# Fifth up-projection chunk's halo on VectorE, last two chunks' transposes among the down products

### Which function is being tuned?

```python
def conv_glu_mlp(h, w_up, conv_w, conv_b, w_down):
    T = h.shape[1]
    u = h @ w_up                                  # 1024 -> 2 * 2816
    u_pad = jnp.pad(u, ((0, 0), (CONV_WIDTH - 1, 0), (0, 0)))      # CONV_WIDTH = 3
    w = conv_w.astype(u.dtype)
    u = sum(w[i] * u_pad[:, i:i + T] for i in range(CONV_WIDTH)) + conv_b.astype(u.dtype)
    a, g = jnp.split(u, 2, axis=-1)
    return (jax.nn.silu(g) * a) @ w_down          # 2816 -> 1024

x = x + nsa_mixer(rmsnorm(x))                     # the attention part, not touched here
x = x + conv_glu_mlp(rmsnorm(x), ...)
out = rmsnorm(x)
```

### What was edited?

VectorE multiplies the halo of chunks 3 and 4, sixteen weight tiles instead of eight; the second accumulator lies where `v` of the attention was. TensorE sums it ahead of down product 5; the transposes of chunk 4 stand ahead of down product 7 (before: in the middle of chunk 5), those of chunk 5 ahead of down product 9 (before: 2). VectorE's queue has a new order of tiles, taps and SiLUs, and ScalarE's copies of the last two chunks are reordered to match. The weight queue (sync engine) waits for VectorE, too, before it overwrites one of the sixteen tiles.

```diff
--- before.py
+++ after.py
@@ -90,8 +90,7 @@
 BROWS = BRANCHES * HROWS
 BIASES = 4
 
-DVE_CHUNK = 3
-DVE_TILES = {0: (0, 3), 1: (3, 6), 2: (6, 8)}
+DVE_CHUNKS = (3, 4)
 WARM = 12
 
 HALO_PLACE = SPAIRS
@@ -105,6 +104,7 @@
 SPLIT_RING = 3
 
 LAST_DOWN = 3
+LATE_SUM = 5
 
 
 LATE_C2, LATE_PARTS, LATE_KEYS, LATE_FIRST, LATE_LAST, LATE_HALF = 4, 2 * SPLIT_RING, 4, 4, 1, 2
@@ -124,7 +124,8 @@
     return N_UP + sum(CHUNK_BLOCKS[:c]) * SIDES + k * w // D, k * w % D
 
 
-N_HALO = up_tile(DVE_CHUNK, 0)[0]
+N_HALO = up_tile(DVE_CHUNKS[0], 0)[0]
+HALO_TILES = len(DVE_CHUNKS) * KT
 
 
 def last_up_tile(c):
@@ -246,6 +247,7 @@
         kT = [sb(f"kT{b}", [P, PAIRS, T]) for b in range(BRANCHES)]
         bias = sb("bias", [P, BIASES, T])
         assert place[0] - late_keys == LATE_KEYS * D * 4
+        v_off = place[0]
         v = sb("v", [P, TB, BRANCHES * KV])
         kc_g, vc = sb("kc_g", [P, PAIRS, NC]), sb("vc", [P, HD])
         gate_tok, gates, gates_h = sb("gate_tok", [P, 2, GATES]), sb("gates", [P, UNITS, 3]), sb("gates_h", [BROWS, HEADS, 3])
@@ -305,7 +307,8 @@
         uT = late_sb("uT", [P, 2, SIDES, CHUNK, Q])
         conv, th = late_sb("conv", [P, 2, SIDES, CHUNK, OWN]), late_sb("th", [P, 2, CHUNK, OWN])
         fgain = late_sb("fgain", [P, DH])
-        acc = late_sb("acc", [P, HALO, CHUNK * P * SIDES])
+
+        acc = [late_sb("acc", [P, HALO, CHUNK * P * SIDES]), at(v_off, "acc_second", [P, HALO, CHUNK * P * SIDES])]
 
         late_p = place[0]
         wh, wl = sb("wh", [P, SPLIT_RING, D], F32R), sb("wl", [P, SPLIT_RING, D], F32R)
@@ -454,7 +457,7 @@
                     wait_low(sp, split_index(before))
                 elif before is not None:
                     wait_used(sp, before)
-                    if N_HALO <= before < N_HALO + KT:
+                    if N_HALO <= before < N_HALO + HALO_TILES:
 
                         sp.wait_ge(halo_mult, HALO * (before - N_HALO + 1))
                 elif s == RING:
@@ -744,7 +747,7 @@
             act.wait_ge(x1_done, 2)
             a.activation(sq1h[:, :], x1h[:, :], ACT.Square, accum_out=sumsq[:, TB + 3:TB + 4]).then_inc(x1_squared, 1)
 
-            def u_copy(c):
+            def u_own(c):
 
                 w = CHUNK_BLOCKS[c] * P
                 wait_used(act, last_up_tile(c))
@@ -753,8 +756,12 @@
                 if c >= 2:
                     act.wait_ge(uT_ready, c - 1)
                 a.activation(u_tok[:, c % 2, 0:w], bank[c % 2][:, 0:w], ACT.Identity, scale=u_factor[:, 0:1]).then_inc(u_copied, 1)
-                if c == DVE_CHUNK:
-                    act.wait_ge(halo_summed, 1)
+
+            def u_halo(c):
+
+                w = CHUNK_BLOCKS[c] * P
+                if c in DVE_CHUNKS:
+                    act.wait_ge(halo_summed, DVE_CHUNKS.index(c) + 1)
                 a.activation(uh_tok[:, c % 2, 0:w // 2], bank[2 + c % 2][:, 0:w // 2], ACT.Identity, scale=u_factor[:, 1:2]).then_inc(uh_copied, 1)
 
             def gate_silu(c):
@@ -770,13 +777,22 @@
                     act.wait_ge(conv_done, convs(c - 2))
                 copy(uT[:, c % 2, :, 0:n, HALO:Q], tr[0][:, 0:n * P].rearrange("p (b s t) -> p s b t", b=n, s=SIDES)).then_inc(uT_done, 1)
 
-            for c in range(CHUNKS + 1):
-                if c < CHUNKS:
-                    u_copy(c)
+            for c in range(CHUNKS - 2):
+                u_own(c)
+                u_halo(c)
                 if c:
                     gate_silu(c - 1)
-                if c < CHUNKS:
-                    channels_first(c)
+                channels_first(c)
+
+            u_own(CHUNKS - 2)
+            gate_silu(CHUNKS - 3)
+            u_own(CHUNKS - 1)
+            u_halo(CHUNKS - 2)
+            u_halo(CHUNKS - 1)
+            channels_first(CHUNKS - 2)
+            gate_silu(CHUNKS - 2)
+            channels_first(CHUNKS - 1)
+            gate_silu(CHUNKS - 1)
             act.wait_ge(x1_squared, 1)
             for z in range(2):
                 act.wait_ge(x2_done, z + 1)
@@ -1040,26 +1056,42 @@
             def halo_tiles(first, end):
 
 
-                for k in range(first, end):
-                    tile = slots[slot_of(N_HALO + k)[0]]
-                    wait_tile(dve, N_HALO + k)
+                for n in range(first, end):
+                    i, k = divmod(n, KT)
+                    tile = slots[slot_of(N_HALO + n)[0]]
+                    wait_tile(dve, N_HALO + n)
                     for t in range(HALO):
                         if k == 0:
-                            v_.tensor_scalar(acc[:, t, :], tile[:, :], hT2h[:, k, t:t + 1], 1.0, ALU.mult, ALU.mult).then_inc(halo_mult, 1)
+                            v_.tensor_scalar(acc[i][:, t, :], tile[:, :], hT2h[:, k, t:t + 1], 1.0, ALU.mult, ALU.mult).then_inc(halo_mult, 1)
                         else:
-                            dve.wait_ge(halo_mult, HALO * (k - 1) + t + 1)
-                            v_.scalar_tensor_tensor(acc[:, t, :], tile[:, :], hT2h[:, k, t:t + 1], acc[:, t, :], ALU.mult, ALU.add).then_inc(halo_mult, 1)
+                            dve.wait_ge(halo_mult, HALO * (n - 1) + t + 1)
+                            v_.scalar_tensor_tensor(acc[i][:, t, :], tile[:, :], hT2h[:, k, t:t + 1], acc[i][:, t, :], ALU.mult, ALU.add).then_inc(halo_mult, 1)
 
             dve.wait_ge(hT2_done, 2)
             dve.wait_ge(vec_in, 16)
-            for c in range(CHUNKS + 1):
-                if c:
-                    silu(c - 1)
-                if c in DVE_TILES:
-                    halo_tiles(*DVE_TILES[c])
-                if c < CHUNKS:
-                    conv_halo(c)
-                    conv_end(c)
+            halo_tiles(0, 4)
+            conv_halo(0)
+            conv_end(0)
+            halo_tiles(4, 6)
+            silu(0)
+            halo_tiles(6, 7)
+            conv_halo(1)
+            conv_end(1)
+            halo_tiles(7, 10)
+            silu(1)
+            conv_halo(2)
+            conv_end(2)
+            halo_tiles(10, 12)
+            silu(2)
+            conv_halo(3)
+            conv_end(3)
+            halo_tiles(12, 13)
+            silu(3)
+            halo_tiles(13, HALO_TILES)
+            for c in (CHUNKS - 2, CHUNKS - 1):
+                conv_halo(c)
+                conv_end(c)
+                silu(c)
             wait_used(dve, N_END - LAST_DOWN - 1)
             v_.tensor_tensor(x1[:, :], sc[0][:, :], x1[:, :], ALU.add).then_inc(y_added, 1)
             dve.wait_ge(y_added, 1)
@@ -1403,13 +1435,13 @@
                     m = t_.transpose(tr[1][:, b * P:(b + 1) * P], uh_tok[:, c % 2, b * P:(b + 1) * P], ident[:, :])
                 m.then_inc(uT_ready, 1)
 
-            def sum_halo():
-
-
-                pe.wait_ge(halo_mult, HALO * KT)
+            def sum_halo(i):
+
+
+                pe.wait_ge(halo_mult, HALO * KT * (i + 1))
                 for t in range(HALO):
                     for q in range(4):
-                        m = t_.matmul(bank[2 + DVE_CHUNK % 2][HTOK * q:HTOK * q + HTOK, 0:DQ], pick[:, t, :], acc[:, t, DQ * q:DQ * q + DQ],
+                        m = t_.matmul(bank[2 + DVE_CHUNKS[i] % 2][HTOK * q:HTOK * q + HTOK, 0:DQ], pick[:, t, :], acc[i][:, t, DQ * q:DQ * q + DQ],
                                       start=(t == 0), stop=(t == HALO - 1))
                 m.then_inc(halo_summed, 1)
 
@@ -1427,13 +1459,13 @@
                     wait_tile(pe, up_tile(c, k)[0])
                     for z in range(SIDES):
                         m = t_.matmul(bank[c % 2][OWN * z:OWN * z + OWN, 0:w], hT2[:, k, :], side(k, z), start=(k == 0), stop=(k == KT - 1))
-                    if c == DVE_CHUNK:
+                    if c in DVE_CHUNKS:
                         m.then_inc(whole, 1)
                     if k == 3 and c == 0:
                         halo_channels()
-                    elif k == 1 and c == DVE_CHUNK + 1:
-                        sum_halo()
-                    elif k == 3:
+                    elif k == 1 and c == DVE_CHUNKS[0] + 1:
+                        sum_halo(0)
+                    elif k == 3 and c < CHUNKS - 1:
                         channels(c - 1)
                     if k == 5 and c == 0:
                         pe.wait_ge(rows_made, 6)
@@ -1442,7 +1474,7 @@
                         t_.matmul(sc[1][:, DQ + 1:DQ + 2], quarters[:, :], sumsq[:, TB + 3:TB + 4], start=True, stop=True).then_inc(rows_ready, 1)
                 if c == 0:
                     pe.wait_ge(hT2_done, 2)
-                for k in range(KT if c != DVE_CHUNK else 0):
+                for k in range(KT if c not in DVE_CHUNKS else 0):
                     for q in range(4):
                         n, col = up_tile(c, k)
                         m = t_.matmul(bank[2 + c % 2][HTOK * q:HTOK * q + HTOK, 0:w // 2], hT2h[:, k, :],
@@ -1450,7 +1482,11 @@
                     if k == KT - 1 or up_tile(c, k)[0] != up_tile(c, k + 1)[0]:
                         m.then_inc(whole, 1)
             for f in range(FT):
-                if f == 2:
+                if f == LATE_SUM:
```

(4 more changed lines are left out.)

### What did one profiled run look like?

One profiled execution on the slowest core, in us unless ns is written; L12 is line 12 of the kernel. 1 busy time (PEld: TensorE's weight loads), 2 busy tenths in 40 slices (PEclk: granted clock), 3 DMA queues, 4 the chain that ended last, 5 costly groups with the idle time before them and its releaser, 6 DMA issues.

```text
span 232.4 us, 3949 instructions; the slowest of 8 cores (228.9 to 232.4 us)
## 1 busy us (share of the span) xinstructions
PE 223.6 (96%) x1552; PEld 136.2 (59%) x1552; DVE 121.0 (52%) x282; ACT 69.1 (30%) x138; POOL 70.6 (30%) x116
## 2 busy tenths in 40 slices
PE   8599999999999999999999999999999999999992
PEld 8478854588887677678886534353434333553341
DVE  5385600596965614442558302182669897566012
ACT  3277301288431745552213101002030311221001
POOL 3001200809980224654000000060509294153000
PEclk9979999999999999999999999999999999999997
DMA  6989997799962092069999999999999999994001
GB/s 135 241 248 286 285 335 272 179 305 322 338 230 90 1 353 100 0 193 269 314 322 348 333 327 378 280 313 307 353 327 341 339 319 326 304 340 178 0 0 45
DMA packets 17586, 57.94 MB, mean 249 GB/s; under 512 B 2080, under 2 KB 2720, under 8 KB 17568
## 3 DMA queue, kind: packets, MB, share of 16 engines
q1 hardware_dynamic: 16704, 56.50, 75.2%
q10 hardware_dynamic: 864, 1.20, 1.8%
HBM read 57.43 MB, written 0.26 MB: 248 GB/s over the span
## 4 chain that ended last, share of the span: by engine, by line
PE 62%; issue 16%; POOL 12%; DMA 4%; DVE 3%; ACT 1%; SPq 1%; POOLq 0%; DVEq 0%; ACTq 0%
POOL conv L568 11%; PE bank L1109 9%; PE bank L1310 9%; PE bank L1330 6%; PE bank L1134 6%; PE bank L1429 5%; DMA slot<-weights 4%; PE bank L1094 3%; PE bank L1340 3%; PE bank L1243 3%; PE bank L1096 3%; PE bank L1095 3%; PE bank L1216 2%; PE bank L1141 2%; DVE conv L1030 2%
## 5 line engine op out<-in xcount | busy, mean ns | idle before, releaser
L1429 PE MATMUL bank<-slot,hT 128*64 128x512 f32 (+1 forms) x192 | 40.7, 563 | 0.0
L568 POOL TENSOR_SCALAR conv<-uT,vec 128x64 f32<-128x64 f32 x44 | 25.6, 597 | 30.8 <-ACT uT L623 30.8
L1429 PEld LDWEIGHTS bank<-slot,hT 128*64 128x64 f32 x192 | 12.6, 136 | 20.9 <-issue 20.0
L1030 DVE SCALAR_TENSOR_TENSOR conv<-uT,vec,conv 128x64 f32<-128x64 f32 x88 | 20.8, 283 | 6.6 <-POOL conv L568 1.8
L524 POOL TENSOR_TENSOR rstd_tok<-meansq,half_pow 128x6 f32<-128x6 f32 (+2 forms) x3 | 4.1, 1380 | 59.9 <-DVE meansq L1009 27.4
L616 ACT ACTIVATE wh<-slot 128x1024 fp32r<-128x1024 f32 x10 | 10.6, 1060 | 29.7 <-DMA slot<-weights 16.0
L551 POOL TENSOR_TENSOR blk<-c,vec 128x256 f32<-128x256 f32 x16 | 16.3, 1056 | 6.8 <-PE bank L1186 6.8
L889 DVE CUSTOM_DVE_ANT_0 prob<-bank,bias 128x512 f32<-128x512 f32 (+1 forms) x17 | 10.9, 688 | 13.1 <-PE bank L1216 10.1
L1330 PE MATMUL bank<-slot,blk 128*128 128x256 f32 x64 | 17.3, 385 | 0.0
L796 DVE TENSOR_TENSOR wl<-slot,wh 128x1024 fp32r<-128x1024 f32 x10 | 12.9, 1296 | 8.2 <-ACT wh L616 8.2
L1051 DVE SCALAR_TENSOR_TENSOR acc<-slot,hT2h,acc 128x1024 f32<-128x1024 f32 x14 | 17.1, 1283 | 0.0
(11 more groups left out here) (212 smaller groups left out, 361.4 us busy)
## 6 DMA issues: line engine op xcount, KB each, us to landing
slot<-weights SPq DMA_DIRECT2D x100, 512.0 KB, 12.4
xT_s<-xT SPq DMA_DIRECT2D x8, 256.0 KB, 6.6
slot<-weights SPq DMA_DIRECT2D x4, 256.0 KB, 8.3
tab<-positions ACTq DMA_DIRECT2D x1, 673.5 KB, 4.1
x<-x_own SPq DMA_DIRECT2D x1, 256.0 KB, 8.3
fgain<-final_gain SPq DMA_DIRECT2D x1, 256.0 KB, 12.0
out<-result SPq DMA_DIRECT2D x1, 256.0 KB, 2.0
wg<-w_gate ACTq DMA_DIRECT2D x1, 192.0 KB, 11.4
```

What stands on the lines that cost most here:

```text
L568: g_.tensor_scalar(conv[:, c % 2, side, b, :], uT[:, c % 2, side, b, HALO:Q], vec[:, V_TAP + 2 * 2 * FT + m:V_TAP + 2 * 2 * FT + m + 1], v ...
L1030: v_.scalar_tensor_tensor(conv[:, c % 2, side, b, :], uT[:, c % 2, side, b, tap:tap + OWN], gain(V_TAP + tap * 2 * FT + m), conv[:, c % 2, ...
L1429: m = t_.matmul(bank[c % 2][OWN * z:OWN * z + OWN, 0:w], hT2[:, k, :], side(k, z), start=(k == 0), stop=(k == KT - 1))
```

### How long did it take before?

| | |
|---|---|
| time, median of 2 runs | 233.28 us (232.46 to 234.11) |
| the profiled execution's own time | 234.17 us |
| its span, slowest core (core 2) | 232.4 us (all cores 228.9 to 232.4) |
| busy: PE, DVE, ACT, POOL | 223.6 (96%), 121.0 (52%), 69.1 (30%), 70.6 (30%) us |
| granted TensorE clock, tenths, first six of 40 slices (5.8 us each) | 9 9 7 9 9 9, and 9 in all others but the last, 7 |
| down products L1460 (19 of 22), busy | 16.7 us |
| own up products L1429, busy | 40.7 us |
| halo products on TensorE L1448 (five chunks), busy | 16.6 us |
| halo products on VectorE L1051 + L1048, busy | 17.1 + 1.4 us |
| tap products on VectorE L1030, on GpSimd L568, busy | 20.8, 25.6 us |

### What did the forecast say?

TensorE was taken to set the time from 150 us, with VectorE's queue making it wait at the second sum: 233.3 - 3.6 (halo) + 1.0 (sum) + 6.1 (idle) + 1.8 (clock) = 238.6 us, range 235.6 to 241.2.

### Did it help?

Change in run time: +2.2%.

The kernel after took 238.56 us (median of 11 runs, 237.68 to 240.04) against 233.91 us before (10 runs), a ratio of 1.0221 with a 95% interval of 1.0187 to 1.0256. A second measurement gave 238.76 us against 232.96, 1.0242 (1.0218 to 1.0265). The change costs 4.7 us in the one and 5.8 us in the other; only the second interval lies wholly above 2%.

A forecast was written before the change was run, and what follows sets the result against it.

The forecast's parts named there:

- TensorE bounds the stretch and has 2.6 us less work.: From 150 us to the last down product: TensorE has no wait, loses 3.66 us of halo products, gains a 1.07 us sum.
- The sixteenth tile is done 61.5 us after 152.0, at 213.4.: VectorE's new queue ahead of the second sum: tiles 36.7 us, taps about 18.3, SiLUs and copies 4.5, waiting some 2.
- Idle for 6.1 us.: Ahead of the second sum: TensorE arrives at 207.3 us and stands idle about 6.1 us until VectorE's sixteenth tile.
- A lower clock behind the wait, 1.8 us.: Behind TensorE's wait at the second sum: a lower granted clock adds 1.8 us, after about 1.7 lost early in the kernel.
- The taps of chunk 4 just fit ahead of down product 16, those of chunk 5 ahead of the last ones.: Behind the second sum: fifth chunk's conv, some 7.5 us from transposes to aT, fits before the seventeenth product; sixth's before the last.
- The microsecond or two that this chain might have added: Behind the second sum: the conv chain could add a microsecond or two more, not counted in the sum.
- A slot held longer by VectorE costs nothing.: Weight slots VectorE holds longer: no cost, as only the last weight tile waits for one of the new eight.
- The way to the other side: Clock stays up and VectorE's queue packs 1.5 us tighter: 235.3 us, within 2%; chance of "the same" 0.33.

### Why was the prediction right, and by which steps?

The main cause, with its number: VectorE's queue. With sixteen weight tiles to multiply ahead of the second halo sum it is done 63.6 us after it has made `hT2h`, the operand of the halo products, and TensorE is there after 57.7. TensorE stands still for 5.95 us (5.8 to 6.0 on all eight cores), then runs for 3 to 4 us at half clock, 2.0 us more. Against that stand 2.6 us saved: the down products begin 4.7 us earlier, but 1.0 us for the second sum, 0.8 us for the moved transposes and 0.3 us for more breaks between groups of products come back behind their start. Together that is 5.4 us, as measured: the stretch from `hT2h` to the first of the last three down products grew from 74.86 to 80.30 us (mean of eight cores).

With the last three tiles' multiplications left out of VectorE's queue the wait was gone; that run had a lower clock, and with this taken off the stretch is some 72.1 us (an estimate), 2.7 less than before. With only the transposes moved it was 74.89 us, measured on two cores at the full clock, so their place costs nothing.

- "TensorE bounds the stretch and has 2.6 us less work." Right: the down products begin 4.70 us earlier where 4.4 were forecast (3.6 for the halo, 0.8 for the moved transposes), and the other 0.3 us, of breaks between groups of products, come back behind their start.
- "The sixteenth tile is done 61.5 us after 152.0, at 213.4." Measured 212.8 with a queue that began 0.2 us sooner, so 0.4 us high. It worked because the queue was summed instruction by instruction in its new order, from durations of the old trace; VectorE's share of the whole span (52%) says nothing of this. Between 150 and 200 us it is busy for 43 of 50 us now, against 36 before.
- "Idle for 6.1 us." Measured 5.95.
- "A lower clock behind the wait, 1.8 us." Close, and with some luck: the size was carried over from a wait of 2.48 us early in the kernel, less than half as long, and it fitted because in both cases TensorE ran for 3 to 4 us at half clock behind the wait (early in the kernel the granted clock was 0.50 from 12 to 14 us and 0.80 in the next two). With six unused products in the wait, so that the clock stayed up, the stretch shrank by 2.0 us and the measured time by 2.9 (1.0242 to 1.0131 of the kernel before). The granted clock was 0.50, 1.2 GHz, from shortly after 209 to about 216 us. The Trainium skill, "TensorE: Matmul & The Clock Gate", section "What's actually happening", has it that "the default state is throttled, and activity releases the throttle"; by that rule a wait costs speed on the work behind it, and the trace agrees.
- "The taps of chunk 4 just fit ahead of down product 16, those of chunk 5 ahead of the last ones." They did, by 1.1 and 0.3 us: from the transposes to `aT` it took 8.2 us where 7.5 were forecast, but `aT` was ready at 225.5 us for a product that began at 226.6, and at 228.9 for 229.2. The microsecond or two that this chain might have added did not come.
- "A slot held longer by VectorE costs nothing." No wait of TensorE for weights appears from 150 us on; the transfers ended near 211 us, the last product that needs one began at 229.
- The way to the other side, 235.3 us with the clock up and VectorE's queue 1.5 us shorter, failed on both conditions in the kernel as it was. With the clock held up by the unused products alone it was 235.82 us.

The sum forecast was 5.3 us over 233.3; the two measurements have 4.65 and 5.80. The measured times, 238.56 and 238.76 us, lie closer to 238.6 than the terms deserve: the kernel before alone came out at 233.91 and 232.96 us in the two measurements.

What was not foreseen before the experiments: a lone 64-column product costs as much as a pair, and the wait that comes up ahead of a later down product, when the sum is moved back by seven of them, costs clock as well.

### What carries over to other kernels?

Before work is given to an engine that is "half idle", write its queue down in order up to the point where the bounding engine needs the result, and compare the two arrival times: here 18.4 us of VectorE work was to save 3.6 us of TensorE, the queue had room for some 12 of them, and the other 6 became a wait. Add the clock to every new wait of TensorE of this size: 5.95 us of waiting cost 8 us. Moving the consumer later helps only if the whole chain behind it has slack; with the sum seven down products later, 5 us of waiting stood ahead of the product that needed the chain's end.

### What did the runs show of the hardware?

- A float32 product with 64 stationary columns into one half of the PSUM partitions took 0.86 us from its start to the next one's (5.31 us for six in a row); the two products of a down step, one into each half, also took 0.86 us together (4.51 us for five such pairs). Products for the same half did not run side by side. The Trainium skill, "TensorE: Matmul & The Clock Gate", section "Part 3: Packing small matmuls — row/col tiling", describes products at different tile positions running concurrently; these numbers agree.
- GpSimd's eight tap products took 3.35 us when VectorE waited or did only its own taps, and 6.27 us when they began beside VectorE's long accumulations into `acc_second`. Nearly all of the difference is the first product: 3.15 us, against 0.39 where VectorE was idle. Timeline of GpSimd in the kernel after:

```profile
194.27 6.27 POOL L571 TENSOR_SCALAR conv<-uT,vec 128x64 f32<-128x64 f32 x8 [4.12 <-ACT uT L626]
218.91 3.35 POOL L571 TENSOR_SCALAR conv<-uT,vec 128x64 f32<-128x64 f32 x8 [18.37 <-ACT uT L626]
```

  The Trainium skill, "GPSIMD Engine Reference", section "Specifications", names contention with VectorE instructions that have two SBUF inputs; by it the accumulations, which read the tile and `acc`, are what slows GpSimd, and the trace agrees for them. VectorE's taps have two such inputs too, and beside them a product of GpSimd took 0.44 us.
- This may have cost VectorE's queue time. Each of VectorE's first taps needs a product of GpSimd, and as long as GpSimd is at work they start 0.42 us apart, afterwards 0.20. Both kinds in the fourth chunk of the kernel after, VectorE's timeline from 198.8 to 200.45 us and from 200.8 to 202.3 us:

```profile
198.88 1.55 DVE L1046 SCALAR_TENSOR_TENSOR conv<-uT,vec,conv 128x64 f32<-128x64 f32 x4
...
200.58 1.85 DVE L1046 SCALAR_TENSOR_TENSOR conv<-uT,vec,conv 128x64 f32<-128x64 f32 x9
```

  At 0.20 us each the sixteen taps of a chunk would take some 3.2 us; they took 4.73, 4.42 and 4.47 in the second to fourth chunk, so up to 4 us of the queue ahead of the second sum may be waiting for GpSimd. That is an estimate, and no run here tests it.
- VectorE's accumulations did not suffer: 7.26 us for six of 128x1024 before and after, with GpSimd at work or not.
